# Three more places for high parts, one raw place fewer and two weight units split instead of multiplied raw, in a hybrid encoder layer on eight cores

## The chip, the cores and the metric

The kernel runs on one Trainium2 chip, as one program on all 8 of its cores. The metric is the device time of the slowest core, in microseconds (us). Engines are called by the short names of the profile: PE is TensorE's matmuls and PEld its weight loads, DVE is VectorE, ACT is ScalarE, POOL is GpSimd, SP is SyncE, which here only starts transfers (DMA).

## The reference, cut to what matters

One encoder layer for 512 tokens of width 1024, all in float32: a feed-forward block, a mixer with two attention branches, a cross attention into 256 memory tokens, and a second feed-forward block, each followed by a normalization. The output comes in chunks of 64 tokens, which is what a core owns in the second half.

```
x = layer_norm(ALPHA*x + 0.5*swiglu(x, ffn1_w_gate, ffn1_w_up, ffn1_w_down), ln1_g, ln1_b)
x = layer_norm(ALPHA*x + hybrid_mixer(x, mix_w_in, ..., w_branch_swa, w_branch_fox, w_out), ln2_g, ln2_b)
x = layer_norm(ALPHA*x + memory_cross_attention(x, mem, w_q, w_k, w_v, w_o), ln3_g, ln3_b)
x = layer_norm(ALPHA*x + 0.5*swiglu(x, ffn2_w_gate, ffn2_w_up, ffn2_w_down), ln4_g, ln4_b)

# in hybrid_mixer: z = x @ mix_w_in, split into queries, keys, values, forget logits and gates
c = cumsum(log_sigmoid(forget_logits + b_forget), over the tokens)       # for the second branch
o_s = sliding_window_attention(q_s, k_s, v_s)                             # "swa"
o_f = softmax(q_f k_f^T * scale + c_i - c_j, causal) v_f                  # "fox"
merged = gates[0] * (o_s @ w_branch_swa) + gates[1] * (o_f @ w_branch_fox)
return merged @ w_out
```

## The kernel before, in words

**Two halves.** Until about 378 us of the profiled execution every core computes what all 512 tokens need (the first feed-forward block and its normalization). From there on a core works on its own chunk of 64 tokens, with keys and values for all tokens, up to its 64 rows of the output.

**The stream of weights.** The second half reads its weights as 70 *units* of 1 MB (128 x 2048 float32), always in the order of the table `STREAM`. With unit numbers: fox_k0 0, swa_kv 1, swa_q 2 and 3, fox_k1 4, fox_q 5 and 6, fox_v0 7, gates 8 to 13, fox_v1 14, the last gates 15 and 16, swa_out 17 and 18, mem_v0 19, fox_out 20 and 21, mem_v1 22, mix_out 23 to 26, mem_v2 27, mem_q 28 to 31, mem_v3 32, mem_out 33 to 36, and the second feed-forward block 37 to 69 (its last eleven, 59 to 69, are ffn_down).

**What happens to a unit.** SP starts its transfer into a *raw place* (`w_raw`; 13 places of 8 KB per partition) once the unit that had the place has been used up by TensorE. TensorE multiplies in single passes only numbers of the shorter type fp32r, so a float32 matrix is split: ACT copies each half of a unit to its *high part* (`w_high`, fp32r, in one of 6 *high places*; `prep_to`), DVE subtracts it from the raw numbers and leaves the *low part* in the raw place (`w_low`; `split_to`), and TensorE multiplies with both: 16 matmuls of 512 columns for most units of a tile of 64 tokens, high and low in turn. The units in the set `UNSPLIT` are not split: TensorE multiplies their raw float32 numbers in four-pass matmuls, 8 of them (L1068), with no work for ACT and DVE. There are six of them before.

**What sets the order.** Each engine runs its own program, written out by hand. `prep_to(u)` on ACT and `split_to(u)` on DVE treat all units up to u that are not yet done, at that place of the program; a place in the code so decides what an engine must finish ahead of the next step. Which place a unit gets is worked out by `slots` from the tables `EARLY_RAW`, `NEW_RAW`, `EARLY_HIGH` and `NEW_HIGH`: oldest first, with new places joining at the units named there, when older contents of that memory are dead.

**The middle of the program, on DVE and PE.** The result of mix_out comes as two tiles of 512 columns, half 0 from units 23 and 24, half 1 from 25 and 26. DVE adds each to the residual in `add_to_residual` (L2290, L2293, L2295: three operations), then `own_layer_norm(0)` normalizes (L2301 to L2324, with a step on POOL, L823). PE meanwhile multiplies mem_v2 (L843 to L845), turns the normalized rows (L1096), ACT and DVE split them into `x_pair`, and PE multiplies mem_q with them, units 28 to 31, then folds the queries (L1102).

**The cumulative sum.** `ls` (`forget_gate` in the trace) is the log sigmoid, made by DVE (L2199); PE multiplies it with the triangular matrix `later` in four blocks of 128 tokens (L1163), whose four calls are 8 matmul records.

**The end.** After unit 69 DVE adds both halves to the residual and normalizes; in each half it runs L2317 (`centred_half`: minus the mean, times the gain) and L2324 (`normal_half`: times 1/deviation, plus the bias). Each finished half is stored by SP (L680).

## Time and profile before

| what | value |
|---|---|
| time, median of 3 runs | 637.8 us (637.25 to 638.26) |
| time of the profiled execution | 637.35 us |
| its span (slowest of the 8 cores) | 635.5 us; the eight: 631.2 to 635.5 us |
| busy on that core | PE 615.2 us (97%), DVE 513.1 (81%), ACT 371.9 (59%), POOL 106.8 (17%) |
| granted clock of TensorE, mean | 0.994 to 0.997 over the cores |
| moved by DMA | 150.23 MB, mean 236 GB/s over the span |

The span runs from the first to the last instruction of a core; the time of an execution is a little longer. All times of rows are from the span's start, on the slowest core. The start of a row's first instruction, its duration, the engine, the line, the operation, output and inputs by name, their shape, and the count stand in one line; in brackets at its end stands how long the engine had been idle before it and what released it.

### The profile page before, as it was taken

What the parts mean: (1) busy time and instruction counts of PE and PEld (TensorE: products, weight loads), DVE (VectorE), ACT (ScalarE), POOL (GpSimd) and SP (SyncE); (2) the same over time, 40 slices, a digit from 0 to 9 for tenths busy, and PEclk for the clock granted to TensorE, in tenths of its full rate; (3) what the DMA queues carried; (4) which work ended last, traced back from release to release, by engine and by line L of the source; (5) the groups of instructions that cost most, each with busy time, mean ns of one, the idle gap of its engine ahead of it and who ended that gap; (6) DMA issues with size and microseconds to landing.
All of it is one profiled execution on the core that took longest, in us unless ns stands there. A gap on an engine that the chain in (4) does not pass through costs nothing.

```text
span 635.5 us, 9457 instructions; the slowest of 8 cores (631.2 to 635.5 us)
## 1 busy us (share of the span) xinstructions
PE 615.2 (97%) x3684; PEld 531.0 (84%) x3684; DVE 513.1 (81%) x612; ACT 371.9 (59%) x507; POOL 106.8 (17%) x92
## 2 busy tenths in 40 slices
PE   6999999999999999999999999999999999999994
PEld 5888999999999999999988997688677668677863
DVE  3586998699789979978886975756679988898887
ACT  3545655455455444654554664777587467788871
POOL 0040240433154042306100400000000000000000
PEclk9999999999999999999999999999999999999998
DMA  8859956895797499459956784556999999999980
GB/s 249 261 129 322 199 132 169 261 226 141 247 193 199 92 328 212 122 142 300 197 190 233 224 284 185 198 199 205 333 277 319 345 332 333 349 344 345 339 281 18
DMA packets 34299, 150.23 MB, mean 236 GB/s; under 512 B 3888, under 2 KB 3888, under 8 KB 24784
## 3 DMA queue, kind: packets, MB, share of 16 engines
q1 hardware_dynamic: 24848, 120.47, 55.8%
q0 software_dynamic: 9408, 29.17, 22.2%
q8 instruction: 29, 0.48, 0.3%
q14 instruction: 14, 0.11, 0.1%
HBM read 127.34 MB, written 2.36 MB: 204 GB/s over the span
## 4 chain that ended last, share of the span: by engine, by line
PE 79%; issue 14%; DVE 3%; DMA 2%; ACT 1%; POOL 0%; POOLq 0%; SPq 0%; DVEq 0%; ACTq 0%
PE bank L924 29%; PE bank L850 9%; PE bank L843 9%; PE bank L844 9%; PE bank L845 9%; PE bank L1072 3%; PE bank L1073 3%; DMA raw<-in_ffn_plain 2%; PE bank L1068 1%; PE bank L869 1%; DVE w_low L1830 1%; PE bank L1312 1%; PE bank L1163 1%; PE bank L1331 1%; PE bank L1227 1%
## 5 line engine op out<-in xcount | busy, mean ns | idle before, releaser
L1830 DVE TENSOR_TENSOR w_low<-w_raw,w_high 128x1024 fp32r<-128x1024 f32 x128 | 148.2, 1218 | 25.2 <-ACT w_high L1579 25.0
L1579 ACT ACTIVATE w_high<-w_raw 128x1024 fp32r<-128x1024 f32 x128 | 125.5, 1049 | 2.5 <-DMA w_raw<-in_stream 2.4
L1830 DVE TENSOR_TENSOR ring_lo<-raw,ring_hi 128x1024 fp32r<-128x1024 f32 x60 | 84.1, 1404 | 31.4 <-ACT ring_hi L1417 31.2
L1417 ACT ACTIVATE ring_hi<-raw 128x1024 fp32r<-128x1024 f32 x60 | 63.3, 1058 | 49.2 <-DMA raw<-in_ffn_groups 19.6
L924 PE MATMUL bank<-xT_hi,ring_lo 128*128 128x256 f32 x288 | 81.5, 283 | 0.0
L924 PE MATMUL bank<-xT_lo,ring_hi 128*128 128x256 f32 x288 | 81.5, 283 | 0.0
L924 PE MATMUL bank<-xT_hi,ring_hi 128*128 128x256 f32 x288 | 81.4, 283 | 0.0
L924 PE MATMUL bank<-x_s,ring_hi 128*128 128x256 f32 x432 | 78.4, 283 | 0.0
L924 PEld LDWEIGHTS bank<-x_s,ring_hi 128*128 128x128 f32 x432 | 68.3, 192 | 1.1
L924 PE MATMUL bank<-x_s,ring_lo 128*128 128x256 f32 x216 | 61.1, 283 | 0.0
L1072 PE MATMUL bank<-w_high,x_pair 128*128 128x512 f32 (+1 forms) x148 | 57.8, 394 | 0.1
L924 PEld LDWEIGHTS bank<-xT_lo,ring_hi 128*128 128x128 f32 x288 | 55.3, 192 | 0.4
L924 PEld LDWEIGHTS bank<-xT_hi,ring_hi 128*128 128x128 f32 x288 | 55.3, 192 | 0.4
L1073 PE MATMUL bank<-w_low,x_pair 128*128 128x512 f32 (+1 forms) x148 | 55.6, 380 | 0.0
L924 PEld LDWEIGHTS bank<-xT_hi,ring_lo 128*128 128x128 f32 x288 | 55.3, 192 | 0.0
L1417 ACT ACTIVATE ring_hi<-wd 128x1024 fp32r<-128x1024 f32 x28 | 29.6, 1056 | 26.1 <-PE bank L924 10.6
L1981 DVE TENSOR_TENSOR xa<-xa,bank 128x512 f32<-128x512 f32 x66 | 42.1, 679 | 0.0
L924 PEld LDWEIGHTS bank<-x_s,ring_lo 128*128 128x128 f32 x216 | 41.4, 192 | 0.0
L1830 DVE TENSOR_TENSOR ring_lo<-wd,ring_hi 128x1024 fp32r<-128x1024 f32 x28 | 34.2, 1221 | 5.4 <-ACT ring_hi L1417 5.4
L1459 ACT ACTIVATE corner<-bank 128x512 f32<-128x512 f32 x27 | 16.1, 597 | 38.3 <-PE bank L924 38.3
L1072 PEld LDWEIGHTS bank<-w_high,x_pair 128*128 128x128 f32 x148 | 27.9, 188 | 7.7 <-issue 1.4
L1073 PEld LDWEIGHTS bank<-w_low,x_pair 128*128 128x128 f32 x148 | 27.9, 188 | 4.9 <-issue 0.2
(317 smaller groups left out, 1424.5 us busy)
## 6 DMA issues: line engine op xcount, KB each, us to landing
w_raw<-in_stream SPq DMA_DIRECT2D x70, 1024.0 KB, 12.9
raw<-in_ffn_groups SPq DMA_DIRECT2D x36, 512.0 KB, 6.6
wd<-in_ffn_w_down SPq DMA_DIRECT2D x10, 1024.0 KB, 8.5
t<-in_ffn_w_down SPq DMA_DIRECT2D x10, 512.0 KB, 10.2
raw<-raw POOLq DMA_DIRECT2D x9, 512.0 KB, 5.0
raw<-gate_t POOLq DMA_DIRECT2D x9, 512.0 KB, 7.0
raw<-in_ffn_plain SPq DMA_DIRECT2D x8, 512.0 KB, 8.2
t<-wd POOLq DMA_DIRECT2D x5, 512.0 KB, 9.5
```

The costliest lines, as they stand in the source:

```text
L843: pe.matmul(dst, hi, mhi, start=start, stop=False)
L844: pe.matmul(dst, hi, mlo, start=False, stop=False)
L845: return pe.matmul(dst, lo, mhi, start=False, stop=stop)
L850: mm = pe.matmul(dst, a, b, start=False, stop=True, skip_group_check=True)
L924: mm = pe.matmul(dst, a[:, k, cols], b[:, k, :], start=fresh, stop=True, skip_group_check=True)
L1072: pe.matmul(dst, act_pair, hi[:, j, cols], start=start, stop=False)
L1073: return pe.matmul(dst, act_pair, lo[:, j, cols], start=False, stop=stop)
L1417: nc.scalar.activation(dst, src, copy).then_inc(unit_hi, 1)
L1459: nc.scalar.activation((corner_0, corner_1, corner_2)[i][:, :], bank(g % 2), copy).then_inc(snap, 1)
L1579: nc.scalar.activation(w_highs[HIGH_SLOT[u]][:, cols], w_raw[W_SLOT[u]][:, cols], copy).then_inc(w_hi, 1)
L1830: nc.vector.tensor_tensor(dst, src, hi.bitcast(F32), ALU.subtract).then_inc(done, 1)
L1981: nc.vector.tensor_tensor(dst, dst, product_bank(q, bb), ALU.subtract if q in (4, 5) else ALU.add)\
```

## The change

- **Two units fewer in `UNSPLIT`:** mix_out+3 (unit 26) and mem_q (unit 28) are now split like the rest. Four unsplit units are left, all in the second feed-forward block.
- **High places:** places 6 and 7 are each used once (by unit 14 and unit 16), place 8 joins at unit 23 and stays. From unit 29 on seven are in rotation, six before.
- **Raw places:** 12, where there were 13; the one at `z_h` is gone (its memory is high place 8). The place that joined at unit 24 no longer does, and the last ones keep their units.
- **Bounds moved:** in the stretch of swa_out and fox_out ACT and DVE treat units at other places of their programs: `prep_to` and `split_to` go to swa_out+1 ahead of the fox values, and mem_v0 and fox_out follow from there. In the mix_out loop DVE's `split_to` goes to mix_out+3 ahead of residual 0, and to mem_q ahead of residual 1.
- **Cumulative sum:** `ls` is split too (one small operation on ACT, one on DVE), `later` is read as fp32r, and four calls of four-pass float32 become eight single-pass matmuls.
- **Last normalization:** the order on DVE is L2317, L2317, L2324, L2324; the transfers of its gain and bias now wait until unit 69 has landed, where they waited for the norm before.

```diff
-UNSPLIT = frozenset((U["mix_out"] + 3, U["mem_q"], U["ffn_wide"] + 7, U["ffn_wide"] + 15, U["ffn_down"] + 1,
+UNSPLIT = frozenset((U["ffn_wide"] + 7, U["ffn_wide"] + 15, U["ffn_down"] + 1,
                      U["ffn_down"] + 5))
-EARLY_RAW, NEW_RAW = 7, {22: (7,), 24: (9,), 28: (10, 8), 43: (11,), 45: (12,)}
-EARLY_HIGH, NEW_HIGH = 4, {U["mem_q"] + 1: (4, 5)}
+EARLY_RAW, NEW_RAW = 7, {22: (7,), 28: (9, 8), 43: (10,), 45: (11,)}
+EARLY_HIGH, NEW_HIGH = 4, {U["fox_v1"]: (6,), U["gates3"] + 1: (7,), U["mix_out"]: (8,), U["mem_q"] + 1: (4, 5)}
+HIGHS_USED_ONCE = (6, 7)
-            sp.wait_ge(own_norm, 4)
+            sp.wait_ge(w_landed[W_SLOT[W_UNITS - 1]], W_COUNT[W_UNITS - 1])
             sp.dma_start(gain[:, :], t["ln4_g"].to_broadcast([CHUNK, D])).then_inc(last_gains, 16)
-            pe.wait_ge(ls_made, 1)
+            pe.wait_ge(ls_made, 3)
             for b in range(TB):
-                mm = pe.matmul(bank(4)[0:FOX_HEADS, :], ls[:, b, :], later[:, b, :], start=b == 0, stop=b == TB - 1)
+                pe.matmul(bank(4)[0:FOX_HEADS, :], ls_hi[:, b, :], later[:, b, :], start=b == 0, stop=False)
+                mm = pe.matmul(bank(4)[0:FOX_HEADS, :], ls_lo[:, b, :], later[:, b, :], start=False, stop=b == TB - 1)
+            act.wait_ge(ls_made, 1)
+            high(ls_hi[:, :, :], ls[:, :, :], ls_made)
-            prep_to(U["swa_out"])
+            prep_to(U["swa_out"] + 1)
             act.wait_ge(w_used, used_count(U["fox_v1"]))
             for b in range(TB):
                 high(vf[:, b, :], bank(4 + b), vf_out)
+            prep_to(U["mem_v0"])
-                prep_to(U["swa_out"] + half + 1)
+                prep_to(U["mem_v0"] + half + 1)
-            prep_to(U["fox_out"])
+            dve.wait_ge(ls_made, 2)
+            low(ls_lo[:, :, :], ls[:, :, :], ls_hi[:, :, :], ls_made)
-            split_to(U["swa_out"])
+            split_to(U["swa_out"] + 1)
+            split_to(U["mem_v0"])
-                split_to(U["swa_out"] + half + 1)
+                split_to(U["mem_v0"] + half + 1)
-            split_to(U["fox_out"])
-                for half in range(2):
-                    centred_half(n, half)
-                    normal_half(n, half)
                 if n < 2:
                     for half in range(2):
+                        centred_half(n, half)
+                        normal_half(n, half)
+                    for half in range(2):
                         x_low_half(n, half)
+                else:
+                    for half in range(2):
+                        centred_half(n, half)
+                    for half in range(2):
+                        normal_half(n, half)
             for half in range(2):
-                split_to((U["mix_out"] + 2, U["mem_v2"])[half])
+                split_to((U["mix_out"] + 3, U["mem_q"])[half])
                 add_to_residual(T_MIX + half, U["mix_out"] + 2 * half + 1, half)
```

What this makes of DVE's program around mix_out stands below, first before the change. A row is a line, the operation, output and inputs; `x2` are the two halves of one unit. Here `w_raw_101` is raw place 0 and `w_high_127` high place 0; the lows are those of unit 23 (ahead of `y_pair`, the turned merged rows), 24 and 25, and 27.

```order
L1830 TENSOR_TENSOR w_low_115<-w_raw_102,w_high_130 128x1024 x2
L2282 SCALAR_TENSOR_TENSOR y_pair<-bank,y_pair 128x4x64 x2
L1830 TENSOR_TENSOR w_low_123<-w_raw_110,w_high_127 128x1024 x2
L1830 TENSOR_TENSOR w_low_116<-w_raw_103,w_high_128 128x1024 x2
L2290 SCALAR_TENSOR_TENSOR xa<-xa,bank 64x512
L2293 TENSOR_TENSOR xa<-xa,rows_lo 64x512
L2295 BN_STATS stats<-xa 64x6
L1830 TENSOR_TENSOR w_low_118<-w_raw_105,w_high_129 128x1024 x2
L2290 SCALAR_TENSOR_TENSOR xa<-xa,bank 64x512
```

The same stretch of DVE's program after the change, where `w_raw_101` is raw place 0 and `w_high_125` high place 0; the lines are numbered 12 to 14 higher.

```order
L1842 TENSOR_TENSOR w_low_114<-w_raw_102,w_high_133 128x1024 x2
L2296 SCALAR_TENSOR_TENSOR y_pair<-bank,y_pair 128x4x64 x2
L1842 TENSOR_TENSOR w_low_115<-w_raw_103,w_high_126 128x1024 x2
L1842 TENSOR_TENSOR w_low_116<-w_raw_104,w_high_127 128x1024 x2
L1842 TENSOR_TENSOR w_low_117<-w_raw_105,w_high_128 128x1024 x2
L2304 SCALAR_TENSOR_TENSOR xa<-xa,bank 64x512
L2307 TENSOR_TENSOR xa<-xa,rows_lo 64x512
L2309 BN_STATS stats<-xa 64x6
L1842 TENSOR_TENSOR w_low_118<-w_raw_106,w_high_125 128x1024 x2
L1842 TENSOR_TENSOR w_low_122<-w_raw_110,w_high_133 128x1024 x2
L2304 SCALAR_TENSOR_TENSOR xa<-xa,bank 64x512
```

Ahead of residual 0 three units are split (24, 25, 26) where there were two, and between the residuals two (27, 28) where there was one. On SP the transfers of units 21 to 29 went, before the change, to these places (`w_raw_110` is the place that is gone):

```order
L670 DMA w_raw_101<-in_stream 128x2048
L670 DMA w_raw_108<-in_stream 128x2048
L670 DMA w_raw_102<-in_stream 128x2048
L670 DMA w_raw_110<-in_stream 128x2048
L670 DMA w_raw_103<-in_stream 128x2048
L670 DMA w_raw_104<-in_stream 128x2048
L670 DMA w_raw_105<-in_stream 128x2048
L670 DMA w_raw_111<-in_stream 128x2048
L670 DMA w_raw_109<-in_stream 128x2048
```

And now they go to these:

```order
L672 DMA w_raw_101<-in_stream 128x2048
L672 DMA w_raw_108<-in_stream 128x2048
L672 DMA w_raw_102<-in_stream 128x2048
L672 DMA w_raw_103<-in_stream 128x2048
L672 DMA w_raw_104<-in_stream 128x2048
L672 DMA w_raw_105<-in_stream 128x2048
L672 DMA w_raw_106<-in_stream 128x2048
L672 DMA w_raw_110<-in_stream 128x2048
L672 DMA w_raw_109<-in_stream 128x2048
```

Units 24 to 27 each moved to a place whose unit before is used up later: unit 27 waits for the use of unit 19 where it waited for unit 18.

## Rows read from the trace of the kernel before

**Rows 1.** The page: span, busy time by engine, costliest group of DVE.
```profile
span 635.5 us, 9457 instructions; the slowest of 8 cores (631.2 to 635.5 us)
...
PE 615.2 (97%) x3684; PEld 531.0 (84%) x3684; DVE 513.1 (81%) x612; ACT 371.9 (59%) x507; POOL 106.8 (17%) x92
...
L1830 DVE TENSOR_TENSOR w_low<-w_raw,w_high 128x1024 fp32r<-128x1024 f32 x128 | 148.2, 1218 | 25.2 <-ACT w_high L1579 25.0
```

**Rows 2.** Windows: length, busy of PE, PEld, DVE, ACT, POOL, clock, DMA share, GB/s.
```profile
10.00:13.00 3.00, 0.00 (x0) 0.02 (x1) 0.20 (x2) 1.06 (x1) 0.00 (x0) 1.00 0.79 279
13.00:17.00 4.00, 3.98 (x21) 4.00 (x22) 2.35 (x2) 1.06 (x1) 0.59 (x1) 0.57 1.03 335
465.00:615.00 150.00, 147.15 (x741) 113.28 (x740) 130.31 (x156) 112.47 (x157) 3.09 (x4) 1.00 1.00 338
```

**Rows 3.** Timeline of PE, 400.3 to 404.6 us (the cumulative sum).
```profile
400.71 3.60 PE L1163 MATMUL bank<-later,forget_gate 128*8 128x512 f32 x8
404.24 0.50 PE L843 MATMUL bank<-xT_hi,w_high 128*128 128x512 f32 x1
```

**Rows 4.** Timeline of PE, 389.2 to 393.1 us (16 single-pass matmuls, then the next).
```profile
389.24 0.39 PE L1133 MATMUL bank<-xT_hi,wf_pair 128*16 128x512 f32 x1
...
392.92 0.28 PE L843 MATMUL bank<-w_high,xT_hi 128*128 128x256 f32 x1
```

**Rows 5.** Timeline of DVE, 399 to 402 us.
```profile
399.55 0.19 DVE L2199 SCALAR_TENSOR_TENSOR forget_gate<-forget_z,forget_log 128x32 f32<-128x32 f32 x1 [0.97 <-ACT forget_log L1647]
```

**Rows 6.** Timeline of ACT, 399 to 402 us.
```profile
400.81 0.59 ACT L1615 ACTIVATE rows_lo<-bank 64x512 f32<-64x512 f32 x1 [1.29 <-PE bank L1073]
```

**Rows 7.** Timeline of DVE, 489 to 523 us.
```profile
492.66 4.62 DVE L1830 TENSOR_TENSOR w_low<-w_raw,w_high 128x1024 fp32r<-128x1024 f32 x4
497.20 0.67 DVE L2290 SCALAR_TENSOR_TENSOR xa<-xa,bank 64x512 f32<-64x512 f32 x1
...
499.23 2.33 DVE L1830 TENSOR_TENSOR w_low<-w_raw,w_high 128x1024 fp32r<-128x1024 f32 x2
501.99 0.68 DVE L2290 SCALAR_TENSOR_TENSOR xa<-xa,bank 64x512 f32<-64x512 f32 x1 [0.43 <-PE bank L1068]
...
509.22 11.43 DVE L1830 TENSOR_TENSOR w_low<-w_raw,w_high 128x1024 fp32r<-128x1024 f32 x10
```

**Rows 8.** Timeline of PE, 496 to 524 us.
```profile
498.36 3.59 PE L1068 MATMUL bank<-w_raw,y_pair 128*128 128x512 f32 x8
501.39 0.79 PE L843 MATMUL bank<-w_high,mem_hi 128*128 128x512 f32 x1
...
507.34 0.46 PE L1096 MATMUL bank<-ident,xa 64*128 64x64 f32 x4
...
508.78 3.67 PE L1068 MATMUL bank<-w_raw,x_pair 128*128 128x512 f32 x8 [0.36 <-issue]
...
517.75 1.96 PE L1102 MATMUL bank<-fold_rows,own_q 128*128 128x64 f32 x16
```

**Rows 9.** Timeline of DVE, 609 to 640 us.
```profile
612.62 11.44 DVE L1830 TENSOR_TENSOR w_low<-w_raw,w_high 128x1024 fp32r<-128x1024 f32 x10
...
629.42 0.73 DVE L2317 SCALAR_TENSOR_TENSOR xa<-xa,mv,gain 64x512 f32<-64x512 f32 x1
630.60 0.74 DVE L2324 SCALAR_TENSOR_TENSOR xa<-xa,rstd_own,bias 64x512 f32<-64x512 f32 x1 [0.44 <-POOL rstd_own L823]
631.26 0.73 DVE L2317 SCALAR_TENSOR_TENSOR xa<-xa,mv,gain 64x512 f32<-64x512 f32 x1
632.10 0.74 DVE L2324 SCALAR_TENSOR_TENSOR xa<-xa,rstd_own,bias 64x512 f32<-64x512 f32 x1
```

**Rows 10.** All accesses of the tile w_raw: the 70 transfers, issue to landing.
```profile
DMA to landing us min/median/max: 5.0/12.9/23.2
```

**Rows 11.** Timeline of DVE, 456 to 459.5 us.
```profile
458.40 0.69 DVE L2240 TENSOR_REDUCE top_f<-bank 128x1 f32<-128x512 f32 x1 [4.84 <-PE bank L1227]
```

**Rows 12.** Timeline of ACT, 612 to 640 us (the last unit's high part).
```profile
619.46 2.01 ACT L1579 ACTIVATE w_high<-w_raw 128x1024 fp32r<-128x1024 f32 x2 [1.30 <-DMA w_raw<-in_stream]
```

More of the change, by code:

```diff
@@ L132, with slots @@
 AHEAD_NORM, AHEAD_GATE, AHEAD_HIGH, AHEAD_LOW, AHEAD_UP = 5, 2, 2, 3, 4
-EARLY_RAW, NEW_RAW = 7, {22: (7,), 24: (9,), 28: (10, 8), 43: (11,), 45: (12,)}
-EARLY_HIGH, NEW_HIGH = 4, {U["mem_q"] + 1: (4, 5)}
-def slots(units, early, new):
+EARLY_RAW, NEW_RAW = 7, {22: (7,), 28: (9, 8), 43: (10,), 45: (11,)}
+EARLY_HIGH, NEW_HIGH = 4, {U["fox_v1"]: (6,), U["gates3"] + 1: (7,), U["mix_out"]: (8,), U["mem_q"] + 1: (4, 5)}
+HIGHS_USED_ONCE = (6, 7)
+def slots(units, early, new, used_once=()):
     where, before, last, oldest_first = {}, {}, {}, list(range(early))
@@ L144, in slots @@
         at = oldest_first.pop(0)
-        oldest_first.append(at)
+        if at not in used_once:
+            oldest_first.append(at)
         where[u], before[u], last[at] = at, last.get(at), u
@@ L150 @@
 W_SLOT, W_BEFORE = slots(range(W_UNITS), EARLY_RAW, NEW_RAW)
-HIGH_SLOT, HIGH_BEFORE = slots(SPLIT_UNITS, EARLY_HIGH, NEW_HIGH)
+HIGH_SLOT, HIGH_BEFORE = slots(SPLIT_UNITS, EARLY_HIGH, NEW_HIGH, HIGHS_USED_ONCE)
 W_COUNT = {u: 16 * sum(W_SLOT[m] == W_SLOT[u] for m in range(u + 1)) for u in range(W_UNITS)}
@@ L330, in program @@
         eps = place("eps", [P, 1], F32)
-        raw_places = (z_r, z_r + 8192, z_r + 16384, z_raw, z_v, z_lo, z_lo + 8192, z_a + 4096, z_p, z_h, z_xl + 8192, z_km, z_xh)
+        raw_places = (z_r, z_r + 8192, z_r + 16384, z_raw, z_v, z_lo, z_lo + 8192, z_a + 4096, z_p, z_xl + 8192, z_km, z_xh)
         w_raw = [place(f"w_raw{i}", [P, UNIT], F32, at)
@@ L337, in program @@
         w_highs = [place(f"w_high{i}", [P, UNIT], F32R, at)
-                   for i, at in enumerate((z_hi + 8192, z_hi + 16384, z_hi, z_lo + 16384, z_q, z_xl))]
+                   for i, at in enumerate((z_hi + 8192, z_hi + 16384, z_hi, z_lo + 16384, z_q, z_xl, z_p, z_q, z_h))]
         x_own = xa[0:CHUNK, 0, :]
@@ L364, in program @@
         prob_fT = place("prob_fT", [P, 2, TB, P], F32, z_q)
-        later = place("later", [P, TB, SEQ], F32, z_q)
+        later = place("later", [P, TB, SEQ], F32R, z_q)
         gates = place("gates", [CHUNK, 2 * D], F32, z_xl)
@@ L399, in program @@
                           for i, name in enumerate(("z", "abs", "log", "gate")))
+        ls_hi, ls_lo = (place(f"ls_{name}", [P, TB, FOX_HEADS], F32R, z_k + 2048 + 4 * TB * FOX_HEADS * i)
+                        for i, name in ((4, "hi"), (5, "lo")))
         top_s, ntop_s, sum_s, esink, inv_s = (place(f"{name}_s", [P, PAIRS], F32) for name in ("top", "ntop", "sum", "esink", "inv"))
@@ L662, in _ @@
                 elif W_SLOT[u] == 9:
-                    sp.wait_ge(w_used, used_count(U["gates3"] + 1))
+                    sp.wait_ge(f_probT, PAIRS)
                 elif W_SLOT[u] == 10:
-                    sp.wait_ge(f_probT, PAIRS)
-                elif W_SLOT[u] == 11:
                     sp.wait_ge(m_scores, 2)
@@ L1574, in prep_to @@
                             act.wait_ge(w_used, used_count(HIGH_BEFORE[u], half))
+                        elif HIGH_SLOT[u] == 6:
+                            act.wait_ge(swa_turned, 1)
+                        elif HIGH_SLOT[u] == 7:
+                            act.wait_ge(f_products, 3)
+                        elif HIGH_SLOT[u] == 8:
+                            act.wait_ge(f_scores, PAIRS)
+                            act.wait_ge(w_used, used_count(U["gates3"] + 1))
                         elif HIGH_SLOT[u] >= EARLY_HIGH:
```

## The prediction, made before the changed kernel ran

> **What bounds the kernel now.** I read the page first: the span of the slowest core is 635.5 us, and PE is busy for 97% of it, DVE for 81% [rows 1]. That makes PE the bound on average, but 97% also means that stages with waits are few and must be found one by one. Next I laid the second half in windows. From 465 to 615 us PE is busy 147.15 of 150 us, DVE 130.31, and the transfers take a share of 1.00 at 338 GB/s [rows 2]: three resources are nearly full at once. Then I followed the timelines of DVE and PE through the stretch that the change touches. Between 492.66 us and 523 us DVE has work back to back: four lows, a residual, two lows, the other residual, the norm, then ten lows in 11.43 us [rows 7]. It waited only 0.43 us ahead of residual 1. Counting ten lows in 11.43 us gives **1.144 us from one low to the next**, so 2.29 us for a unit. PE takes a split unit of 8 single-pass pairs at some 1.8 us (matmuls of this shape follow each other at 0.23 us, below). So wherever units are split just ahead of their use, DVE is the slower of the two, and there an unsplit unit relieves DVE at PE's expense.
>
> **The cumulative sum.** Eight records of L1163 begin at 400.71 us and PE goes on at 404.24 us: 3.53 us [rows 3]. The nearest single-pass row is the forget logits' matmuls, also with few weights and 512 columns: 16 of them fit between 389.24 and 392.92 us, 0.23 us each [rows 4]. Eight new ones take 1.84 us. The saving is **1.69 us**. The two new operations have 32 elements per partition. The operation that makes the logits took 0.19 us and ended at 399.74 us [rows 5]; ACT sat idle for 1.29 us until 400.81 us [rows 6]. A copy and a subtraction of some 0.2 us each end near 400.25 us, before PE gets there at 400.71 us; without that cover they would cost 0.4 us. From 404 us up to the mix_out tiles PE is the pace, so I let the lead run through to there. The moved bounds around swa_out and fox_out change when DVE and ACT treat units, in a stretch where DVE has idle time (4.84 us ahead of 458.40 us [rows 11]); I cost them at nothing, between a loss of 0.5 us and a gain of 0.5 us.
>
> **The two units that are now split.** For PE each saves: mix_out+3 ran from 498.36 us until the next unit could go at 501.39 us or a little later [rows 8], 3.0 to 3.4 us against 1.8 us, so 1.2 to 1.6 us; mem_q likewise (3.67 us [rows 8]). If PE were the pace, the pair would give back up to 3.2 us. But DVE gets four lows more, 4 x 1.144 = 4.58 us, and by its program all of them lie between 492.66 us and residual 1. I walk that through in the clock of the run before, with starts from [rows 7]:
> - Lows of units 24, 25, 26: 492.66 + 6 x 1.144 = 499.52 us. Residual 0 takes 499.23 - 497.20 = 2.03 us: 501.55 us.
> - Lows of 27 and 28: 4 x 1.144 = 4.58 us. Residual 1 begins at 506.13 us, where it began at 501.99 us: 4.14 us later (4.58 less the idle 0.43).
> - From residual 1 to the lows that follow the norm it took 509.22 - 501.99 = 7.23 us. All of it is a chain (residual, norm, turning, split of `x_pair`), so those lows begin at 513.36 us.
> - Units 29, 30, 31: 6 x 1.144 = 6.86 us, ready at 520.22 us. PE's last four matmuls behind the last low take 0.92 us: mem_q ends at 521.14 us. It ended at 517.75 us, where the folding begins [rows 8].
>
> The stage is **3.4 us later** in spite of PE's shorter work. PE is done with mix_out earlier, waits some 2 us for the low of unit 27, does mem_v2 (5.9 us, from 501.39 to 507.34 us [rows 8]), and waits again for the norm. What is late next is the memory attention, a chain of short steps through PE, DVE and ACT, and nothing behind it has slack for PE to take back: the second feed-forward block is PE at full pace. If DVE's lows cost only 0.95 times as much, or the idle were larger, the stage is 0.5 us better; the bounds of this term are +2.5 and +4.2 us.
>
> The rule of the Trainium skill, page "VectorE: DVE Perf Modes", section on the TRN2 errata, gives (N+151)/0.96 ns for a float32 `tensor_tensor`, 1224 ns at 1024 elements. The mean of one low is 1218 ns here [rows 1], which agrees, but their starts are 1.144 us apart [rows 7]; by the rule's figure four lows would be 4.90 us and the sum of all terms 0.3 us higher, plus 0.5 us for units 29 to 31.
>
> **The last norm.** Before, DVE ran L2317, L2324, L2317, L2324 with the first L2324 at 630.60 us, just when POOL's result was there after 0.44 us idle, and the last at 632.10 us [rows 9]. Now both L2317 come first: 629.42, 630.12, then L2324 at 630.82 (the POOL result is there) and 631.52 us. That is **0.58 us** sooner for the last store. The gain and bias now start when unit 69 has landed, near 621 us, and are needed at 629.4 us. The shortest of the 70 transfers, each of 1 MB, took 5.0 us [rows 10]; these are 0.25 MB each and the queue is empty, so I expect them at 627 us at the latest. Cover gone would mean a DVE wait of the same length.
>
> **The sum.** 3.4 - 1.69 - 0.58 = +1.1 us. The profiled execution took 637.35 us, 0.45 us under the median of 637.8 us; its span becomes 636.6 us and its time 638.5 us, the median **638.9 us**.
>
> **Transfers.** A unit is 1.049 MB, 3.1 us at 338 GB/s [rows 2]; with the 5.0 us of a lone transfer [rows 10] each time the queue runs dry costs about 1.9 us. One raw place fewer makes unit 27 wait for the use of unit 19, near 482 us, and again one of units 41 to 43 near 533 us: some 4 us of stream lost, with 1.5 us given back since gain and bias (0.5 MB) no longer pass ahead of unit 69. Unit 69 landed at 619.46 us, where ACT took it up after 1.30 us of waiting [rows 12]. Its lows are the last two of the ten from 612.62 us on, so they began near 621.8 us [rows 9]; the high of a half takes 1 us, so it could land 1.3 us later at no cost. With everything else 1.1 to 3.4 us later, the slack is about 2.4 to 4.7 us against a loss of 2.5 us. It just fits, with little to spare.
>
> **Rivals.**
> 1. *DVE eats it*, as above: 638.9 us (638.1 to 639.8). For it: back-to-back DVE rows and the order of its program. Chance 0.48.
> 2. *The stream or the clock comes on top.* If unit 69 is late, 0.5 to 1.5 us. The clock: PE had nothing in 10 to 13 us, and from 13 to 17 us its granted clock was 0.57, near the lower of the two levels, 1.2 GHz [rows 2]. Around 508 to 513 us PE will now idle twice, some 2 and 1 us, with only short transposes between. If the clock falls, the next 1.8 us of work take up to 1.8 us more. Together 640.4 us (639.8 to 642). Against: these idles are shorter, and 465 to 615 us had a clock of 1.00. Chance 0.18. The Trainium skill, "TensorE: Matmul & The Clock Gate", on HAM oscillation, has an idle TensorE put on half clock, which is what 13 to 17 us shows; by it this case would come.
> 3. *PE is the pace after all (faster).* If the lows of 24 to 28 are made in DVE's idle time, as the 4.84 us ahead of 458.40 us [rows 11], because earlier units have moved ahead, both units save 1.6 us each: 637.8 - 1.69 - 0.58 - 3.2 = 632.3 us (631.5 to 635). It decides if 4 us of idle reach beyond `y_pair`. Against: the program puts these lows behind `y_pair`, which needs the merged rows from PE. Chance 0.18.
> 4. *Half way.* The lows begin earlier by some of it, or residual 1's delay is partly hidden in PE's mem_v2: 636.8 us (635.5 to 637.9). Chance 0.16.
> 5. *The changed matmul saves nothing*, if its pace is set by weight loads: then 1.7 us less gain, inside case 2.
>
> **How the numbers follow.** 0.2%, 1.28 us, is about what a measurement of this kernel can tell from no change, so faster is below 636.5 us, slower above 639.1 us. Case 1 lies to 0.28 within and 0.20 above; case 2 is slower; case 3 faster; case 4 gives 0.06 faster and 0.10 within. Sum: faster 0.24, same 0.38, slower 0.38. For 8 in 10 the range leaves out most of case 3 and the far end of case 2: 635.8 to 641.2 us.
>
> **What would show it.** In the new profile: PE's cumulative sum in 1.84 us; 4.6 us of lows without idle between residual 0 and residual 1 on DVE; a wait of PE of about 2 us ahead of mem_v2 and again ahead of mem_q; the folding 1.7 us later than 517.75 us (3.4 less the lead); ACT not waiting more than 1.5 us for unit 69; 0.7 us between the last four operations of DVE. Wrong if DVE idles ahead of residual 1, if the lead is lost before 492 us, or if PE's clock falls.

## The result and the profile after

The changed kernel takes 639.76 us (median of 16 executions), the kernel before 637.77 us beside it: a ratio of 1.0031, 95% interval 1.0016 to 1.0046. It is **2.0 us slower** (1.0 to 2.9 us), where 1.1 us was forecast (638.9 us). The profiled execution took 638.84 us, with a span of 637.1 us on its slowest core, now core 1 (before core 7, which had come to the cumulative sum 2 to 4 us after the others). Executions with a half of the chip at a lower clock are left out of all ratios, and two cores of the profiled execution in runs 1 and 3 below, whose clock was low for a long stretch, are left out of their stages.

The page of the kernel after: span, busy time, what the chain that ended last is made of, and the two groups that make high and low parts.

```profile
span 637.1 us, 9470 instructions; the slowest of 8 cores (633.0 to 637.1 us)
...
PE 613.9 (96%) x3684; PEld 531.8 (83%) x3684; DVE 510.7 (80%) x617; ACT 375.8 (59%) x512; POOL 108.7 (17%) x92
...
PE 85%; DVE 6%; DMA 5%; ACT 2%; issue 1%; POOL 0%; DVEq 0%; SPq 0%; ACTq 0%
...
L1842 DVE TENSOR_TENSOR w_low<-w_raw,w_high 128x1024 fp32r<-128x1024 f32 x132 | 153.0, 1218 | 23.5 <-ACT w_high L1589 23.2
L1589 ACT ACTIVATE w_high<-w_raw 128x1024 fp32r<-128x1024 f32 x132 | 129.8, 1051 | 6.6 <-DMA w_raw<-in_stream 6.5
```

PE is busy 1.3 us less than in [rows 1] and the kernel is slower; the last row has the first hint of something that the prediction took to be free: ACT now waits 6.5 us for units to land, 2.4 us before.

Spans mix in how long the first loads took on each core, so I cut the trace of every core at the same instructions of PE and compare stages. "Land" is when unit 69 lands, counted from the first matmul of the cumulative sum.

| stage, us | before, mean of 8 cores | after, mean of 8 | after, the cores |
|---|---|---|---|
| cumulative sum to turning of the merged rows | 90.37 | 88.59 | 88.57 to 88.62 |
| turning to folding of the memory queries | 26.71 | 30.40 | 30.15 to 30.36, one 31.70 |
| folding to the last hidden product (`h_pair`) | 84.40 | 84.40 | all alike |
| from there to the last matmul (ffn_down) | 24.26 | 24.84 | 24.21 to 25.52 |
| last matmul to the end | 9.18 | 8.74 | 8.72 to 8.76 |
| land | 218.8 | 222.4 | 221.1 to 223.7 |

The differences are -1.78, +3.69, 0, +0.58 and -0.44 us, in sum +2.05 us, and the medians differ by 2.0 us. So close an agreement is in part luck: these are means over the cores of one execution each, and the time of an execution is that of its slowest core.

PE's timeline of the kernel after at the sum, core 1. Eight matmuls from 399.66 us, the next product at 401.51 us: 1.85 us, where it was 3.53 us [rows 3].

```profile
399.66 0.39 PE L1165 MATMUL bank<-later,ls_hi 128*8 128x512 f32 x1
...
401.27 0.40 PE L1166 MATMUL bank<-later,ls_lo 128*8 128x512 f32 x1
401.51 0.39 PE L845 MATMUL bank<-xT_hi,w_high 128*128 128x512 f32 x1
```

DVE's timeline of the kernel after, from the turned merged rows to the lows of mem_q, core 1:

```profile
489.86 6.89 DVE L1842 TENSOR_TENSOR w_low<-w_raw,w_high 128x1024 fp32r<-128x1024 f32 x6
496.67 0.67 DVE L2304 SCALAR_TENSOR_TENSOR xa<-xa,bank 64x512 f32<-64x512 f32 x1
...
498.71 4.60 DVE L1842 TENSOR_TENSOR w_low<-w_raw,w_high 128x1024 fp32r<-128x1024 f32 x4
503.24 0.67 DVE L2304 SCALAR_TENSOR_TENSOR xa<-xa,bank 64x512 f32<-64x512 f32 x1
...
510.45 11.43 DVE L1842 TENSOR_TENSOR w_low<-w_raw,w_high 128x1024 fp32r<-128x1024 f32 x10
```

From the first low to residual 1 it is 13.38 us; in [rows 7] it is 501.99 - 492.66 = 9.33 us, so 4.05 us more, and from residual 1 to the next lows 7.21 us against 7.23 us. From the first low to residual 1 no idle time stands in brackets, and that is the point: DVE never waits there. PE does. Its timeline on the same core, with idle time in brackets:

```profile
497.61 0.39 PE L1075 MATMUL bank<-w_low,y_pair 128*128 128x512 f32 x1
499.96 0.50 PE L845 MATMUL bank<-w_high,mem_hi 128*128 128x512 f32 x1 [1.96 <-DVE w_low L1842]
...
507.78 0.43 PE L1098 MATMUL bank<-ident,xa 64*128 64x64 f32 x4 [0.44 <-DVE xa L2343]
509.19 0.46 PE L1098 MATMUL bank<-ident,xa 64*128 64x64 f32 x4 [0.99 <-DVE xa L2343]
```

PE waits 1.96 us ahead of mem_v2 and 0.44 and 0.99 us at the norm. The second wait is shorter than the 2 us foreseen, because mem_v2 itself ran slowly; on core 5, where it did not, PE waited 2.06 us. The granted clock stands in windows (length, busy of PE, PEld, DVE, ACT, POOL, clock, DMA share, GB/s). First core 1, then core 5 of the same execution:

```profile
497.00:501.00 4.00, 2.04 (x8) 1.34 (x8) 3.93 (x6) 3.98 (x5) 0.00 (x0) 1.00 0.95 332
501.00:505.00 4.00, 4.00 (x12) 3.16 (x11) 3.93 (x6) 0.00 (x0) 0.00 (x0) 0.57 1.03 328
505.00:509.00 4.00, 2.76 (x15) 1.90 (x13) 3.36 (x7) 0.38 (x1) 1.01 (x1) 1.00 1.02 344
509.00:513.00 4.00, 3.69 (x17) 2.56 (x18) 3.36 (x6) 3.31 (x5) 1.08 (x2) 1.00 1.02 340
```

```profile
501.00:505.00 4.00, 2.70 (x12) 1.89 (x11) 3.39 (x8) 0.00 (x0) 1.01 (x1) 1.00 1.00 356
505.00:509.00 4.00, 2.25 (x11) 1.83 (x12) 3.04 (x6) 1.47 (x3) 1.08 (x2) 0.74 1.04 344
509.00:513.00 4.00, 4.00 (x11) 3.12 (x10) 4.00 (x4) 4.00 (x6) 0.00 (x0) 0.50 1.04 320
```

On core 1 the clock falls inside mem_v2, where the norm hides it. On core 5 it falls to the level of 1.2 GHz (0.50) around the turning of the rows and inside mem_q, on the path: that is the core with 31.70 us, 1.5 us more than the best. No core is spared: between 496 and 515 us the clock falls in mem_v2 on seven of the eight, and at mem_q on core 5 and, for half as long and 0.2 us of the stage, on cores 4 and 6.

The end, on ACT of core 1 (idle in brackets). Four units in a row are waited for, 3.4 us together, where in [rows 12] only the last was, for 1.30 us:

```profile
613.78 2.00 ACT L1589 ACTIVATE w_high<-w_raw 128x1024 fp32r<-128x1024 f32 x2 [0.65 <-DMA w_raw<-in_stream]
616.66 2.01 ACT L1589 ACTIVATE w_high<-w_raw 128x1024 fp32r<-128x1024 f32 x2 [0.88 <-DMA w_raw<-in_stream]
620.12 2.01 ACT L1589 ACTIVATE w_high<-w_raw 128x1024 fp32r<-128x1024 f32 x2 [1.45 <-DMA w_raw<-in_stream]
622.57 2.01 ACT L1589 ACTIVATE w_high<-w_raw 128x1024 fp32r<-128x1024 f32 x2 [0.44 <-DMA w_raw<-in_stream]
```

And on DVE, the last lows with a hole of 1.04 us, then the last norm in its new order:

```profile
613.28 6.90 DVE L1842 TENSOR_TENSOR w_low<-w_raw,w_high 128x1024 fp32r<-128x1024 f32 x6
621.21 4.81 DVE L1842 TENSOR_TENSOR w_low<-w_raw,w_high 128x1024 fp32r<-128x1024 f32 x4 [1.04 <-ACT w_high L1589]
...
631.39 1.40 DVE L2336 SCALAR_TENSOR_TENSOR xa<-xa,mv,gain 64x512 f32<-64x512 f32 x2
632.71 1.40 DVE L2343 SCALAR_TENSOR_TENSOR xa<-xa,rstd_own,bias 64x512 f32<-64x512 f32 x2
```

The norm's four operations end 2.72 us after they begin (634.11 us); in [rows 9] it is 3.42 us.

### The profile page after: what moved, and what is told of

Its sections match the earlier page's. It is cut to its first block, busy times and chain, and to the rows that moved or that the text cites. A ratio compares the mean times of both kernels' runs of the same rounds, so it can differ in the third digit from the quotient of the medians.

```text
span 637.1 us, 9470 instructions; the slowest of 8 cores (633.0 to 637.1 us)
## 1 busy us (share of the span) xinstructions
PE 613.9 (96%) x3684; PEld 531.8 (83%) x3684; DVE 510.7 (80%) x617; ACT 375.8 (59%) x512; POOL 108.7 (17%) x92
## 4 chain that ended last, share of the span: by engine, by line
PE 85%; DVE 6%; DMA 5%; ACT 2%; issue 1%; POOL 0%; DVEq 0%; SPq 0%; ACTq 0%
PE bank L926 28%; PE bank L852 9%; PE bank L845 9%; PE bank L846 9%; PE bank L847 9%; PE bank L1074 6%; PE bank L1075 5%; DMA w_raw<-in_stream 4%; DVE w_low L1842 3%; PE bank L1104 2%; DMA raw<-in_ffn_plain 1%; PE bank L1070 1%; PE bank L871 1%; ACT w_high L1589 1%; PE bank L1315 1%
## 5 line engine op out<-in xcount | busy, mean ns | idle before, releaser
L1842 DVE TENSOR_TENSOR w_low<-w_raw,w_high 128x1024 fp32r<-128x1024 f32 x132 | 153.0, 1218 | 23.5 <-ACT w_high L1589 23.2
L1589 ACT ACTIVATE w_high<-w_raw 128x1024 fp32r<-128x1024 f32 x132 | 129.8, 1051 | 6.6 <-DMA w_raw<-in_stream 6.5
L1842 DVE TENSOR_TENSOR ring_lo<-raw,ring_hi 128x1024 fp32r<-128x1024 f32 x60 | 80.8, 1349 | 33.4 <-ACT ring_hi L1420 32.9
L1074 PE MATMUL bank<-w_high,x_pair 128*128 128x512 f32 (+1 forms) x152 | 59.7, 397 | 0.3
L1075 PE MATMUL bank<-w_low,x_pair 128*128 128x512 f32 (+1 forms) x152 | 57.1, 380 | 0.0
L712 POOL TENSOR_TENSOR gate_t<-raw 128x1024 f32<-128x1024 f32 x9 | 28.0, 3111 | 36.3 <-issue 20.6
```

Source lines behind the costliest of these rows:

```text
L712: nc.gpsimd.tensor_tensor(gate_t1[:, :], b11, b12, ALU.add).then_inc(gate_sum[0], 1)
L1074: pe.matmul(dst, act_pair, hi[:, j, cols], start=start, stop=False)
L1075: return pe.matmul(dst, act_pair, lo[:, j, cols], start=False, stop=stop)
L1589: nc.scalar.activation(w_highs[HIGH_SLOT[u]][:, cols], w_raw[W_SLOT[u]][:, cols], copy).then_inc(w_hi, 1)
L1842: nc.vector.tensor_tensor(dst, src, hi.bitcast(F32), ALU.subtract).then_inc(done, 1)
```

## The experiments

Theory after the result: DVE's four lows ahead of residual 1 cost the stage; the raw place costs the stream some us, which reach the end; the clock adds on single cores. The rival: PE's or ACT's own work, or the late stream alone, makes the stage long. In the comparisons of the experiments, which ran on three chips, the kernel before takes 640 to 641 us, where it took 637.8 us above. So each ratio is to the kernel before on the same chip, and the stages decide. The changed kernel itself was not run again.

| run | ratio to before (95%) | merged rows to folding | ffn_down, cores | land, mean |
|---|---|---|---|---|
| 1 sum alone | 0.9955 (0.993 to 0.998) | 26.7 | 24.4 to 29.1 | 220.0 |
| 2 end alone | 0.9958 (0.9928 to 0.9988) | 26.7 | 24.2 | 218.2 |
| 3 changed, both raw | 0.999 (0.9959 to 1.0022) | 26.7 | 25.1 to 28.8 | 220.5 |
| 4 changed, 23 earlier | 1.0015 (0.9983 to 1.0048) | 29.6 to 29.7, three 31.0 | 24.6 to 26.4 | 223.0 |
| 5 sum and end | 0.9923 (0.9898 to 0.9947) | 26.7 | 24.2, one 26.7 | 217.3 |
| 6 changed, 13 raw places | 0.9997 (0.9977 to 1.0018) | 30.15 to 30.34, two 31.4 and 31.7 | 24.2 | 217.2 |
| 7 changed, PE kept busy | 1.0013 (0.9992 to 1.0035) | 30.15 | 25.0 to 27.8 | 223.4 |
| 8 changed, 23 and 25 earlier | 0.9987 (0.9957 to 1.0017) | 28.04, four 28.8 to 29.2 | 24.3 to 29.3 | 221.8 |
| 9 changed, mem_q raw | 0.9994 (0.9978 to 1.0011) | 28.05, five 29.4 | 24.7 to 28.5 | 221.8 |
| 10 candidate | 0.9927 (0.9902 to 0.9952) | 25.8 | 24.2 to 26.4 | 216.6 |
| 11 run 5 again | 0.9893 (0.9877 to 0.9909) | 26.7 | 24.2, two 24.4 and 25.4 | 217.7 |
| 12 run 10 again | 0.9898 (0.988 to 0.9917) | 25.8 | 24.2 to 26.8 | 216.8 |

**1. The sum alone,** on the kernel before: its PE, ACT and DVE part of the diff, nothing else.

```diff
-                mm = pe.matmul(bank(4)[0:FOX_HEADS, :], ls[:, b, :], later[:, b, :], start=b == 0, stop=b == TB - 1)
+                pe.matmul(bank(4)[0:FOX_HEADS, :], ls_hi[:, b, :], later[:, b, :], start=b == 0, stop=False)
+                mm = pe.matmul(bank(4)[0:FOX_HEADS, :], ls_lo[:, b, :], later[:, b, :], start=False, stop=b == TB - 1)
```

> The kernel before with one part of the change: the cumulative sum in single passes. My theory (PE is the pace from there to the merged rows and the lead is carried to the end): the eight matmuls take 1.84 us, the time from the first of them to the turning of the merged rows falls by 1.7 to 1.8 us, nothing later changes, the median is 1.7 us under the kernel before. Rival (the lead is lost where the stream of weights is the bound): under 0.7 us, with unit 69 waited for longer than 1.3 us.

The sum to the merged rows fell from 90.4 to 88.6 us on all cores, and the next two stages did not move. But ffn_down took 24.4 us on the best core and up to 29.1 us. ACT on core 3 (25.3 us) waits for the last two units:

```profile
612.28 2.01 ACT L1582 ACTIVATE w_high<-w_raw 128x1024 fp32r<-128x1024 f32 x2 [1.97 <-DMA w_raw<-in_stream]
615.78 2.01 ACT L1582 ACTIVATE w_high<-w_raw 128x1024 fp32r<-128x1024 f32 x2 [1.49 <-DMA w_raw<-in_stream]
```

The three longest (27.8, 28.2 and 29.1 us) have a fall of the clock on top, behind PE's own wait for the late unit. Core 7 has nearly the landing of core 1 (220.2 and 220.1 us) and takes 27.8 us, where core 1, at a clock of 1.00, takes 26.1 us. The windows of core 7:

```profile
620.00:624.00 4.00, 2.08 (x9) 1.09 (x7) 2.36 (x2) 2.00 (x2) 0.00 (x0) 1.00 0.02 9
624.00:628.00 4.00, 3.92 (x10) 2.79 (x10) 2.05 (x3) 0.59 (x1) 0.00 (x0) 0.57 0.00 0
```

So both hold: the lead is real and runs to 600 us, and there the stream takes back part of it. The ratio gives 2.9 us (1.3 to 4.5): the 1.7 us of the theory is inside, the rival's 0.7 us outside.

**2. The end alone,** on the kernel before.

```diff
-            sp.wait_ge(own_norm, 4)
+            sp.wait_ge(w_landed[W_SLOT[W_UNITS - 1]], W_COUNT[W_UNITS - 1])
```

with the order of the last norm as in the change.

> The kernel before with two parts of the change: the order of the last norm on DVE, and the last gain and bias loaded after unit 69 has landed. Theory: from the last matmul to the end 8.7 to 8.8 us on every core (9.1 before), unit 69 lands about 1.5 us sooner, and since it is waited for hardly at all in the kernel before, the median falls by 0.3 to 0.6 us. Rival (the stream bounds the end already): 1.0 us or more, by the sooner landing.

The last stage is 8.74 us on all cores, 9.18 before: 0.44 us. From unit 45 to 69 a unit takes 3.11 us, where it takes 3.18 us with gain and bias in between: 24 x 0.07 = 1.7 us less for these units. But unit 69 landed only 0.6 us sooner (218.2 against 218.8 us from the sum), because unit 45 had landed 1.0 us later in this execution; the 1.5 us expected are not shown. The ratio gives 2.7 us (0.8 to 4.6), which puts the rival's "1.0 us or more" inside the interval and 0.44 us outside. What gave more than the last stage can't be read from this trace, where ffn_down takes 24.2 us on all eight cores, as there is none of the kernel before from this chip.

**3. Both units raw again,** the rest as changed.

```diff
-UNSPLIT = frozenset((U["ffn_wide"] + 7, U["ffn_wide"] + 15, U["ffn_down"] + 1,
+UNSPLIT = frozenset((U["mix_out"] + 3, U["mem_q"], U["ffn_wide"] + 7, U["ffn_wide"] + 15, U["ffn_down"] + 1,
```

> The changed kernel with one part undone: mix_out+3 and mem_q multiplied raw again (the four lows are gone, PE takes some 3 us more). Places, bounds, cumulative sum and end stay as changed. Theory (DVE's four lows ahead of residual 1 are what costs): from the turning of the merged rows to the folding of the memory queries 26.7 us on every core, as before the change, against 30.1 us; unit 69 still in time or late by some tenths; median 3 to 3.5 us under the changed kernel, 1.5 to 2 under the kernel before. Rival 1 (the raw place and the late stream cost it): the stage stays above 28.5 us. Rival 2 (PE gains by the split): slower than the changed kernel.

26.7 us on every core: the two splits are the whole of the stage's loss; places, bounds and high places cost it nothing. The time did not follow: 0.6 us under the kernel before (from 2.6 us under to 1.4 us over), where 1.5 to 2 us were expected. Unit 69 still lands at 220.5 us, needed by 218 us, and ACT on core 5 waits 4.6 us in four waits, the last three of them here:

```profile
613.96 2.01 ACT L1589 ACTIVATE w_high<-w_raw 128x1024 fp32r<-128x1024 f32 x2 [1.49 <-DMA w_raw<-in_stream]
618.16 2.01 ACT L1589 ACTIVATE w_high<-w_raw 128x1024 fp32r<-128x1024 f32 x2 [2.19 <-DMA w_raw<-in_stream]
620.59 2.01 ACT L1589 ACTIVATE w_high<-w_raw 128x1024 fp32r<-128x1024 f32 x2 [0.43 <-DMA w_raw<-in_stream]
```

I had counted on a landing late by tenths only; ffn_down takes 26.6 us on the mean of six cores, 2.4 us over the 24.2 us of a stage without waits and 1.8 us over the kernel after. So about half of the 3.4 us gained are lost there.

**4. Unit 23 made in idle time,** on the changed kernel; the same edit on DVE.

```diff
                 if half == 0:
-                    prep_to(U["fox_out"] + 2)
+                    prep_to(U["mix_out"])
...
-            split_to(U["mix_out"])
+            split_to(U["mix_out"] + 1)
             for half in range(2):
                 dve.wait_ge(m_hi, half + 1)
```

> The changed kernel, but the high and low parts of unit 23 are made one step earlier, with those of unit 22, while ACT and DVE wait for the rows of fox_out (DVE idles 3.67 us there); unit 24's low takes the place of unit 23's ahead of the turned merged rows. So two lows fewer lie between those rows and residual 1. Theory (DVE's queue ahead of residual 1 is the bound): the stage from the merged rows to the folding is 2.0 to 2.3 us shorter than in the changed kernel (27.8 to 28.1 us), the merged rows come no later, the median 1 to 2.3 us lower. Rival (PE's own work or the landing of units bounds it): under 0.5 us gained in the stage.

Only 0.5 us, near the rival. DVE's timeline on core 2 says what took the place of the queue: 1.44 us for a high part.

```profile
489.01 4.63 DVE L1842 TENSOR_TENSOR w_low<-w_raw,w_high 128x1024 fp32r<-128x1024 f32 x4 [1.44 <-ACT w_high L1589]
```

ACT makes unit 25's high part only behind the turned rows and the memory values. On three cores the clock fell at mem_q, for 1.4 us. The time did not gain the 1 us or more expected: unit 69 lands at 223.0 us.

**5. The sum and the end together,** on the kernel before (the edits of 1 and 2).

> The kernel before with the single-pass cumulative sum and the new end together; places, splits and bounds as before, 13 raw places. In the run with the sum alone the middle gained 1.8 us, but the last eleven units took 24.4 to 26.1 us or more on undisturbed cores, 24.2 before, since unit 69 landed 218 to 222 us after the start of the sum however early PE was. Theory (the stream of weights is a second bound, close behind): with gain and bias out of the stream's way unit 69 lands 1.5 to 2 us sooner, so the last units take 24.2 to 25 us and the median is 1.8 to 2.2 us under the kernel before. Rival (the stream is no bound, the long last units were a disturbance): the sum alone and the end alone add up whatever the landing, 24.2 us on every core.

0.9923, 4.9 us (3.4 to 6.5) under the kernel before on this chip, more than the 1.8 to 2.2 us forecast. The kernel before takes 640.3 us there, not 637.8 us; if it waits for the stream at the end, the sooner landing pays twice, but no trace of it from this chip shows that. On seven cores ffn_down takes 24.2 us, on core 0 26.7 us, with unit 69 landing at 220.6 us, so the rival does not hold.

**6. 13 raw places,** on the changed kernel.

```diff
-EARLY_RAW, NEW_RAW = 7, {22: (7,), 28: (9, 8), 43: (10,), 45: (11,)}
-EARLY_HIGH, NEW_HIGH = 4, {U["fox_v1"]: (6,), U["gates3"] + 1: (7,), U["mix_out"]: (8,), U["mem_q"] + 1: (4, 5)}
+EARLY_RAW, NEW_RAW = 7, {22: (7,), 24: (9,), 28: (10, 8), 43: (11,), 45: (12,)}
+EARLY_HIGH, NEW_HIGH = 4, {U["fox_v1"]: (6,), U["gates3"] + 1: (7,), U["mem_q"] + 1: (4, 5)}
```

> The changed kernel with the raw place at z_h given back (13 places, units 22 to 28 where they were before) and high place 8 left out (6 high places in rotation after unit 29, 4 ahead of it, as before); all units of the middle still split. Theory (one raw place fewer makes the queue run dry at unit 27 and near unit 42): unit 30 lands 12 to 13 us after unit 26 (14 to 17 now), unit 69 two to three us sooner, the last eleven units take 24.2 us on every core (24.2 to 25.5 now), the stage from the merged rows to the folding stays at 30.1 us; median 0.5 to 1 us under the changed kernel. Rival 1: the high place was what fed DVE, the stage gets longer than 30.6 us. Rival 2: the raw place did nothing, landing unchanged.

| mean of 8 cores, us | before | after | run 6 |
|---|---|---|---|
| landing of unit 26 to landing of 30 | 12.1 | 15.6 | 12.3 |
| landing of unit 41 to landing of 45 | 12.3 | 15.7 | 12.6 |
| land | 218.8 | 222.4 | 217.2 |

Beside run 6 the one raw place costs the stream 3.3 us at unit 27, 3.1 us near unit 42, and 5.2 us at unit 69, where two to three had been expected. The second loss needs the longer stage too: run 3 has 12 places with both units raw, and there unit 45 landed 12.8 us after unit 41 and unit 69 landed at 220.5 us. With the place back unit 69 lay ready 1.8 to 3.1 us ahead of its turn on ACT and ffn_down takes 24.2 us on every core. The timeline of ACT on core 4 has no wait for a transfer left behind 613.63 us:

```profile
613.63 4.83 ACT L1591 ACTIVATE w_high<-w_raw 128x1024 fp32r<-128x1024 f32 x5
623.34 0.60 ACT L1627 ACTIVATE rows_lo<-bank 64x512 f32<-64x512 f32 x1 [4.88 <-PE bank L1077]
```

The stage of the middle did not change (30.15 us on the two cores whose clock did not fall at mem_q), so high place 8 had been worth nothing to it. The time is level with the kernel before (0.9997).

**7. PE kept busy** in its three waits, by extra matmuls whose results are overwritten.

```diff
+            for k in range(14):
+                pe.matmul(bank(6)[:, 0:MEM], y_pair[:, k % KC, :], mem1_hi[:, k % KC, :], start=True, stop=True)
             memory_values(2)
```

and 14 and 7 of them ahead of the two turnings of the norm's rows.

> The changed kernel with 35 short matmuls of 256 columns more on PE (their results are overwritten), 14 ahead of mem_v2, 14 and 7 ahead of the two turnings of the normalized rows: the places where PE now waits 2, 2 and 1 us for DVE. Theory (these waits lower the granted clock; where it falls in mem_v2 that is hidden behind the norm, where it falls at mem_q it costs 1.4 us, as on one core in eight): the clock is 1.00 from 500 to 516 us on every core, the stage from the merged rows to the folding takes 30.1 to 30.2 us on all eight, none above 30.3 us; on cores without a fall at mem_q nothing is gained. Rival (the clock is not tied to PE's waiting): some cores still show 31 us or more, or a clock under 0.9.

The theory held on all eight cores: 30.14 to 30.16 us, and a clock of 1.00 through the stage. Core 5 once more, in the windows that answer to those above:

```profile
501.00:505.00 4.00, 4.00 (x21) 3.32 (x20) 3.86 (x8) 0.00 (x0) 0.00 (x0) 1.00 0.99 360
505.00:509.00 4.00, 3.68 (x30) 3.14 (x29) 3.07 (x5) 0.53 (x2) 1.40 (x2) 1.00 1.02 344
509.00:513.00 4.00, 3.89 (x16) 2.52 (x15) 3.72 (x4) 4.00 (x6) 0.69 (x2) 1.00 1.01 333
```

The time stayed that of the kernel before (1.0013), with the stream late at the end (land 223.4 us, ffn_down 26.2 us on the mean); on core 0, with 27.8 us, the clock fell there instead.

**8. Unit 25's high part earlier too,** on run 4.

```diff
-            prep_to(U["mix_out"] + 1)
+            prep_to(U["mix_out"] + 2)
             for half in range(2):
                 act.wait_ge(merged_turned, half + 1)
```

> The run with unit 23 prepared earlier, and ACT makes unit 25's high part too before it waits for the turned merged rows. In that run DVE then waited 1.44 us for this high part and the stage took 29.6 us, 0.5 us less than in the changed kernel. Theory (DVE's queue is the bound, ACT's order was next): DVE goes on at once behind y_pair, the stage takes 28.1 to 28.4 us on cores whose clock does not fall (29.6 before this edit). Rival (PE's own four units bound it): above 29 us. The time of the whole is not lower by as much, since the stream lands unit 69 no sooner: the last units take 25 to 27 us.

28.04 us on four cores: 2.1 us less than in the kernel after, the two lows moved out of the way. The clock fell on these too, behind PE's wait of 2.1 us for the norm, but briefly and at next to no cost; on the other four it fell there for twice as long and cost 0.8 to 1.1 us. The end took back most, as expected: ffn_down takes 26.5 us on the mean, and on the two cores with 28.05 and 29.3 us the clock fell in it too.

**9. mem_q raw alone,** on the changed kernel.

```diff
-UNSPLIT = frozenset((U["ffn_wide"] + 7, U["ffn_wide"] + 15, U["ffn_down"] + 1,
+UNSPLIT = frozenset((U["mem_q"], U["ffn_wide"] + 7, U["ffn_wide"] + 15, U["ffn_down"] + 1,
```

> The changed kernel with one of the two units (mem_q, unit 28) multiplied raw again, mix_out+3 still split; the rest as changed, 12 raw places. Theory (each unit split ahead of residual 1 costs DVE 2.29 us, less what idle DVE had): residual 1 comes 2.2 us sooner, the stage from the merged rows to the folding takes 27.9 to 28.0 us (30.15 with both split, 26.7 with both raw), however long PE takes for the raw unit. Rival (PE's raw unit costs as much as it saves): above 29 us. Unit 69 lands 219 to 223 us after the start of the sum, too late for the last units on most cores (over 24.2 us).

28.04 to 28.07 us on three cores: taking mem_q out of DVE's queue gives 2.1 us (30.15 - 28.05), taking mix_out+3 out as well 1.35 us more (28.05 - 26.7). The rest of its 2.29 us was covered in the kernel before by DVE's idle time and by PE, which went from the raw unit through mem_v2 to the turning without a wait.

The other five cores had 29.4 us, and here the clock fell in mem_v2, which cost nothing in the kernel after. The norm ends 2.3 us sooner than in the kernel after and hides it no longer. Core 0, then core 5, in windows:

```profile
498.00:502.00 4.00, 2.11 (x9) 1.76 (x10) 3.94 (x5) 1.01 (x2) 0.00 (x0) 1.00 1.01 332
```

```profile
498.00:502.00 4.00, 3.59 (x9) 2.87 (x10) 3.86 (x8) 0.00 (x0) 0.00 (x0) 0.57 0.99 330
```

And PE's timeline on core 5, from mem_v2 to the turned rows: 7.26 us, where it is 5.67 us on core 0.

```profile
498.41 0.79 PE L845 MATMUL bank<-w_high,mem_hi 128*128 128x512 f32 x1 [1.96 <-DVE w_low L1842]
...
505.67 0.71 PE L1098 MATMUL bank<-ident,xa 64*128 64x64 f32 x8
```

**10, 11 and 12. A candidate, and it beside run 5.** The edits of 4, 6 and 8 and mem_q raw, with mix_out+3 split.

> A candidate for a better kernel than all so far: the single-pass sum and the new end, 13 raw places, mem_q multiplied raw, mix_out+3 split, with its low paid for in an idle of DVE: units 23's high and low made while the rows of fox_out are awaited, unit 25's high ahead of the turned merged rows. Theory: residual 1 now follows PE's mix_out, some 1.2 to 1.6 us sooner than with both units raw, so the stage takes 25.1 to 25.6 us (26.7); since unit 69 lands 216 to 218 us after the start of the sum and would be needed by 216.7 us, half of it is lost again in the last units (24.2 to 25.5 us). Median 0.3 to 1.2 us under that of the sum and the end on the kernel before. Rival (the fall of the clock behind PE's waits, or ACT's order, takes it back): the stage above 26.3 us.

> The single-pass sum and the new end on the kernel before, once more, to stand on the same chip as the next run. Theory: stage from the merged rows to the folding 26.7 us, last units 24.2 us on nearly all cores, median 1.8 to 4 us under the kernel before.

> The candidate (mix_out+3 split with its low paid for by idle time, mem_q raw, 13 raw places), beside the run above. Theory: its stage takes 25.8 us, 0.9 us less than 26.7; where unit 69 lands in time all of it stays, so its median is 0.3 to 0.9 us under that of the run above. Rival (the stream gives it back): within 0.3 us of it.

The candidate's stage is 25.8 us (25.1 to 25.6 expected), 0.9 us less than with both units raw, on all cores of both profiled executions, and its clock stayed at 1.00 there. It is not the faster kernel, and the rival of run 12 came: 0.9898 (0.988 to 0.9917) beside 0.9893 (0.9877 to 0.9909) for run 5's kernel on the same chip, from five and four executions. Unit 69 lands at 216.8 us on the mean and up to 219.8 us, and is needed by about 217.2 us, so on three and four of the eight cores the end takes back 0.2 to 2.6 us. Both are about 1% faster than the kernel before, beside which the kernel after was 0.3% slower in its own comparison. The simplest is run 5's: the sum, the new end, and nothing of the rest.

## Why the prediction came out as it did

**The way and the size.** Slower by 2.0 us lies in the range of 635.8 to 641.2 us, and the likeliest case had the sign; its own size, +1.1 us, was half of what came. By the stages, 0.6 us of the missing 0.9 us is the wait for the stream in ffn_down, 0.25 us the clock in the middle stage, and 0.14 us the end, less 0.1 us that the sum gained more.

- **Cumulative sum, -1.69 us:** -1.78 us measured; run 1 has it by itself. Eight matmuls at 0.23 us was the right row, and both small operations were hidden.
- **DVE's four lows, +3.4 us:** +3.45 us on the cores that kept their clock (30.15 against 26.7). The walk foresaw 4.14 us at residual 1, measured 4.05 us; foresaw 7.23 us through the norm, measured 7.21 us. Run 3 shows that the lows are all of it, run 9 prices one of them. The figure of the Trainium skill, page "VectorE: DVE Perf Modes", section on the TRN2 errata, by its formula an estimate of 1.224 us for each low, agrees with the 1.218 us that one lasts, but six lows took 6.89 us: back to back they start 1.14 us apart, and by the starts the walk came out within 0.1 us.
- **PE's waits:** two near 2 us were foreseen; they were 1.96 us, and 0.44 and 0.99 us on core 1. The missing part is mem_v2 at the lower clock, in the shadow of the norm; core 5, without a fall there, has 2.06 us.
- **The last norm, -0.58 us:** -0.44 us. DVE gained 0.70 us; from there to the end it was 3.0 us against 2.7 us before (637.1 - 634.1 and 635.5 - 632.8). Each store took 2.3 us to land, before and after; most of the difference lies behind the last landing, 0.66 us to the end of the span against 0.40 us, and why is not shown. Gain and bias were there in time, at 627.5 us on core 1.
- **Transfers, "It just fits, with little to spare": this step failed.** I took the loss of the raw place to be two drains of 1.9 us, less 1.5 us given back. A loss of 2.5 us was left; unit 69 landed 3.6 us later (222.4 against 218.8 us). At the two places the stream lost 3.5 and 3.4 us against the kernel before, and run 6 shows it to be the place: 5.2 us at unit 69. I had counted only the time of an empty queue (5.0 - 3.1 us). That the units behind it are issued late as well, and that the lost time doesn't come back once transfers have a share of 1.00, is in line with these numbers but was not tested by itself. The 1.5 us to be given back are not shown either: run 2 has 0.6 us at unit 69. In the kernel after the late landing cost 0.58 us on the mean and 1.3 us on the slowest core. The sign named for it, ACT waiting over 1.5 us for unit 69, did not show (0.44 us), because the waiting was spread over four units.
- **The clock, a rival at 0.18 together with the stream:** it came, and the prediction had named it as a sign of being wrong. The clock fell on all eight cores, with a cost of 1.5 us on one of them and 0.2 us on two. Run 7 shows the cause, PE's waiting. But most of the falls hit mem_v2, which is off the path in the kernel after, and that I had not weighed; in run 9 the same fall is on the path. The Trainium skill, page "TensorE: Matmul & The Clock Gate", section on HAM oscillation, has a waiting TensorE put on half clock, as the windows show here (0.50). It tells that of waits longer than the 2 us foreseen, so "by it this case would come" did not follow from it; here a wait of 1.96 us was enough, and the measurement decides.
- **The faster rivals** needed lows to move into idle time. The program kept them in their place, as said; run 8 shows that they can be moved, for 2.1 us.

What stays open: why the kernel before takes 637.8 us in the first comparison and 640 to 641 us beside the experiments. Its trace exists from the first alone, and there ffn_down is 24.2 to 24.5 us on every core. That the stream is later beside the experiments is in line with runs 1, 2 and 5, but not shown. Part of it goes with the clock: in 62 of the 71 compared executions of the kernel before there, the slowest core had a mean granted clock of 0.993 or less, and the span of cores with that little was 637.8 us on the mean, that of cores with 0.995 or more 634.1 us. In run 1 such a fall came behind a wait for the last unit and cost 1.6 us.
